# Per-block spectrum waits, an early exponential table, and tiles moved within two attentions

## The edit

`signal_spectrum` waits for the copy of the block that each matmul reads, where it waited for the last copy ahead of all. In the first attention row 0 gets two `gh` tiles, the other `gh` and `ph` tiles stand one row earlier, the last row gets `ga` 0, and `ga` 1 to 4 take the places behind; the ScalarE sigmoids of `gh` stay behind row 7. In the latent attention `kn` 4 to 7 move from ahead of the `on` sums into rows 0 to 3, and the `nb` matmuls behind the first two scores. ScalarE and VectorE follow, and ScalarE runs one small exponential ahead of each attention. Two `turned_hi` and two `turned_lo` steps move later.

```diff
+BESIDE_ATTENTION = [[("gh", 0), ("gh", 1)]] + [[("gh", n)] for n in range(2, KT)] + [[("ph", n)] for n in range(KT)] + [[("ga", 0)]]
-BESIDE_ATTENTION = [[("gh", n)] if n < KT else [("ph", n - KT)] for n in range(H * NT)]
+for _n in range(4):
+    BESIDE_LATENT[_n] = [("kn", 4 + _n)]
-BEFORE_HEAD_NORM = [(1,), (2,), (3, 4), (5,), (6, 7)]
+BEFORE_HEAD_NORM = [(2,), (3,), (4,), (5,), (6, 7)]
...
# TensorE, signal_spectrum
                         ps = take("us", l, o, n)
+                        pe.wait_ge(*read("ut", l, o, r))
                         mm(ps[:, 0:512], dft[:, 4 * part + r, :], uN[:, r, :], start=True,
                            stop=True).then_inc(filled("us", l, o, n), 1)
...
-                    pe.wait_ge(*read("ut", l, o, 3))
                     signal_spectrum(o)
...
# TensorE, first attention
-                    if n == KT:
-                        pe.wait_ge(*after("zh_used", l, 3))
                     for g, j in BESIDE_ATTENTION[n]:
+                        if (g, j) == ("ph", 0):
+                            pe.wait_ge(*after("zh_used", l, 3))
                         tile(g, j)
...
-                tile("ga", 0)
+                tile("ga", 1)
                 values(H - 1)
...
# TensorE, latent attention
-                for h in range(4, MH):
-                    tile("kn", h)
                 row_sums(("on", l), [onsq[:, h, :] for h in range(H)], [("on_sq", l, h) for h in range(H)])
                 for h in range(4, MH):
                     values_tile(h)
-                for h in range(H):
+
+                def head_norm(h):
                     ps = take("nb", l, h)
-                    if h == 0:
-                        pe.wait_ge(*after("on_inv", l))
+                    pe.wait_ge(*after("on_inv", l))
                     broadcast(ps, h, 0).then_inc(filled("nb", l, h), 1)
...
+                    if h >= 4 and i == 0:
+                        pe.wait_ge(*read("kn", l, h))
...
                 mscores(*todo[0])
                 mscores(*todo[1])
+                for h in range(H):
+                    head_norm(h)
...
# ScalarE, first attention
+                link(a(small[:, 60:61], small[:, 4:5], ACT.Exp))
...
-                    if n < KT:
-                        for g, j in BESIDE_ATTENTION[n]:
+                    for g, j in BESIDE_ATTENTION[n]:
+                        if g != "ph":
                             keep(g, j)
...
-                keep("ga", 0)
+                keep("ga", 1)
...
# ScalarE, latent attention
-                for h in range(4, MH):
-                    keep(("kn", l, h), kn[:, h, :])
-                    turned_hi(h - 2)
+                turned_hi(2)
+                turned_hi(3)
                 row_root(("on", l), row_q, P)
+                link(a(small[:, 60:61], small[:, 4:5], ACT.Exp))
                 for h in range(4, MH):
                     keep(("vv", l, h), vn[:, h, :])
-                    if h < 6:
-                        turned_hi(h + 2)
+                    turned_hi(h)
...
+                act.wait_ge(*full("nb", l, H - 1))
                 mexps(*todo[0])
                 mexps(*todo[1])
...
-                        keep((g, l, j), (zm if g == "mz" else zg)[:, j, :])
+                        keep((g, l, j), {"mz": zm, "gz": zg, "kn": kn}[g][:, j, :])
...
# VectorE, first attention
                     weigh(h, i)
-                    if n >= KT:
-                        j = n - KT
+                    for g, j in BESIDE_ATTENTION[n]:
+                        if g != "ph":
+                            continue
                         dve.wait_ge(*full("ph", l, j))
                         dve.wait_ge(*after("gh_sig", l, j // 4))
...
# VectorE, latent attention
-                for h in range(H):
+
+                def norm_head(h):
+
                     dve.wait_ge(*full("nb", l, h))
...
-                turned_lo(6)
-                turned_lo(7)
...
                         mlogits(*todo[n + 2])
+                    if n < 2:
+                        norm_head(2 * n)
+                        norm_head(2 * n + 1)
+                    if n in (4, 5):
+                        turned_lo(n + 2)
```

More of the change, by code:

```diff
@@ L129, in psum_plan @@
             jobs += [("wt", l, h, i)] + ([("o", l, h - 1)] if i == 0 and h else [])
-        jobs += [("ga", l, 0), ("o", l, H - 1)]
+        jobs += [("ga", l, 1), ("o", l, H - 1)]
         for h in range(H):
@@ L152, in psum_plan @@
             jobs += [(g, l, j) for g, j in BESIDE_STATE[ck]]
-        jobs += [("kn", l, h) for h in range(4, MH)] + [("on", l)]
-        jobs += [("vv", l, h) for h in range(4, MH)] + [("nb", l, h) for h in range(H)]
+        jobs += [("on", l)]
+        jobs += [("vv", l, h) for h in range(4, MH)]
         todo = [(h, i) for h in range(MH) for i in range(NT)]
         for n, (h, i) in enumerate(todo):
-            jobs += ([("ms", l, h, i), ("ms", l, *todo[1])] if n == 0 else [])
+            jobs += ([("ms", l, h, i), ("ms", l, *todo[1])] + [("nb", l, j) for j in range(H)] if n == 0 else [])
             jobs += ([("ms", l, *todo[n + 2])] if n + 2 < len(todo) else [])
```

## What the kernel has to compute

```python
# first block, per layer
p = softmax(q @ k.T + rel_bias)                  # 4 heads, two maps each, 512 x 512
w = p[:, :, 0] - lam * p[:, :, 1]
o = rms_norm(w @ v, subln) * (1.0 - lam_init)
y_a = o * silu(z_a)
z = fft_long_conv(hv, filt[:, 0], bias0) * hx1   # order 0
z = fft_long_conv(z, filt[:, 1], bias1) * hx2    # order 1
y_h = z * silu(z_h)
m = sigmoid(g_a) * (y_a @ w_pa) + sigmoid(g_h) * (y_h @ w_ph)
x = x + rms_norm(m @ w_out, post_norm)

# second block, per layer
o_a = rmsnorm(gated_delta_rule(q, k, v, g, beta), gain) * silu(gz)
kv = rmsnorm(mkv) @ w_ukv                        # 8 heads: keys 128, values 128
s = (q_n @ k_n.T + q_r @ k_r.T) * scale          # causal, blocks of 128 queries
o_b = softmax(s) @ v * silu(mz)
x = x + concat(o_a, o_b, o_c) @ w_out
```

## Baseline

| | before |
|---|---|
| median of 3 runs | 2280.62 us (2279.13 to 2281.84) |
| profiled execution: its own time, its span | 2279.09 us, 2276.9 us |
| PE busy | 2136.1 us, 94% |
| DVE busy | 1329.5 us, 58% |
| ACT busy | 912.6 us, 40% |
| chain that ended last | PE 71%, DVE 24%, ACT 3%, issue 2% |
| `us` matmuls of order 0, layer 0 (line 677), start and length | 130.36, 6.88 us |
| TensorE's turn of the first row of the first attention, layer 0 (line 748) | at 281.69, x4 1.09 us |
| the same turn of the next row | at 290.45, x4 0.60 us |
| its first turn of the latent attention, layer 0 (line 1007) | at 1422.35 |

### One profiled run, no edit

One profiled execution on the slowest core, in us unless ns is written; L12 is line 12 of the kernel. 1 busy time (PEld: TensorE's weight loads), 2 busy tenths in 40 slices (PEclk: granted clock), 3 DMA queues, 4 the chain that ended last, 5 costly groups with the idle time before them and its releaser, 6 DMA issues.

```text
span 2276.9 us, 25109 instructions
## 1 busy us (share of the span) xinstructions
PE 2136.1 (94%) x9528; PEld 1569.0 (69%) x9528; DVE 1329.5 (58%) x1954; ACT 912.6 (40%) x1426; POOL 625.9 (27%) x282
## 2 busy tenths in 40 slices
PE   8999999998999999997998999899989899989997
PEld 5777764665777764665766866677767578767775
DVE  6787744537787844547589734434165987244342
ACT  5422354433422354433564233445235633244441
POOL 2233320332233330333332300124433322002252
PEclk9999999998999999998998999999989999999998
DMA  6312321422312321322221012113332200111132
GB/s 232 116 60 98 107 65 56 139 84 83 116 57 101 107 69 52 120 83 96 77 66 56 10 47 75 38 56 107 94 110 77 74 29 19 47 47 47 56 111 83
DMA packets 48048, 180.23 MB, mean 79 GB/s; under 512 B 5555, under 2 KB 6451, under 8 KB 46521
## 3 DMA queue, kind: packets, MB, share of 16 engines
q1 hardware_dynamic: 47800, 178.49, 24.3%
q10 hardware_dynamic: 128, 0.13, 0.0%
HBM read 163.92 MB, written 14.68 MB: 78 GB/s over the span
## 4 chain that ended last, share of the span: by engine, by line
PE 71%; DVE 24%; ACT 3%; issue 2%; DMA 1%; SPq 0%; DVEq 0%; ACTq 0%
PE bank L566 12%; PE bank L575 11%; PE bank L580 11%; PE bank L658 5%; PE bank L802 4%; PE bank L670 2%; PE bank L1014 2%; PE bank L994 1%; PE bank L677 1%; PE bank L741 1%; PE bank L815 1%; DVE rs L1592 1%; PE bank L755 1%; DVE arena L1736 1%; DVE arena L1740 1%
## 5 line engine op out<-in xcount | busy, mean ns | idle before, releaser
L2207 POOL TENSOR_TENSOR w_lo<-wraw,w_hi 128x1024 fp32r<-128x1024 f32 (+1 forms) x222 | 549.4, 2476 | 1483.2 <-ACT w_hi L1080 1483.2
L1080 ACT ACTIVATE w_hi<-wraw 128x1024 fp32r<-128x1024 f32 (+1 forms) x222 | 233.7, 1053 | 691.2 <-PE bank L580 441.7
L566 PE MATMUL bank<-h_hi,w_hi 128*128 128x512 f32 (+1 forms) x1584 | 416.3, 405 | 8.7 <-ACT w_hi L1080 7.6
L575 PE MATMUL bank<-h_lo,w_hi 128*128 128x512 f32 (+1 forms) x1584 | 395.3, 392 | 0.2
L580 PE MATMUL bank<-h_hi,w_lo 128*128 128x512 f32 x1552 | 383.5, 389 | 0.0
L566 PEld LDWEIGHTS bank<-h_hi,w_hi 128*128 128x128 f32 (+1 forms) x1584 | 297.8, 191 | 107.6 <-issue 45.2
L575 PEld LDWEIGHTS bank<-h_lo,w_hi 128*128 128x128 f32 (+1 forms) x1584 | 298.3, 188 | 66.8 <-DVE h_lo L1597 1.7
L580 PEld LDWEIGHTS bank<-h_hi,w_lo 128*128 128x128 f32 x1552 | 290.1, 187 | 61.8
L658 PE MATMUL bank<-arena,wdir 128*128 128x512 f32 x256 | 114.3, 598 | 0.0
L802 PE MATMUL bank<-arena,wdir 128*128 128x512 f32 x208 | 97.8, 605 | 0.5 <-DMA wdir<-in_w_direct 0.3
L1592 DVE RECIPROCAL rs<-rs 128x512 f32<-128x512 f32 x17 | 57.0, 3353 | 69.3 <-ACT rs L1123 69.2
(11 more groups left out here) (350 smaller groups left out, 3322.5 us busy)
## 6 DMA issues: line engine op xcount, KB each, us to landing
wraw<-in_w_split SPq DMA_DIRECT2D x220, 512.0 KB, 3.5
wdir<-in_w_direct SPq DMA_DIRECT2D x44, 512.0 KB, 3.5
x_park<-arena SPq DMA_DIRECT2D x3, 2048.0 KB, 6.3
arena<-x_park SPq DMA_DIRECT2D x3, 2048.0 KB, 7.9
hg_park<-arena SPq DMA_DIRECT2D x2, 2048.0 KB, 8.8
arena<-hg_park SPq DMA_DIRECT2D x2, 2048.0 KB, 8.8
arena<-bias_rows SPq DMA_DIRECT2D x2, 1792.0 KB, 7.2
arena<-in_xT SPq DMA_DIRECT2D x2, 1024.0 KB, 7.1
```

Of the source, the lines that this page charges most:

```text
L566: mm(ps[0:wd, 0:S], hi[:, k, :].bitcast(F32R), h_hi[:, k, :].bitcast(F32R), start=k == 0 and not begun, stop=False)
L575: ins = mm(ps[0:wd, 0:S], hi[:, k, :].bitcast(F32R), h_lo[:, k, :].bitcast(F32R), start=False, stop=bool(parts) and k == KT - 1)
L1080: a(w_hi[:, n % 2, 0:f].bitcast(F32R), wraw[:, n % 2, 0:f], ACT.Copy).then_inc(hi_done, 1)
L2207: nc.gpsimd.tensor_tensor(w_lo[:, n % 2, 0:f].bitcast(F32R), wraw[:, n % 2, 0:f], w_hi[:, n % 2, 0:f], ALU.subtract).then_inc(lo_done, 1)
```

## Timing with the edit

New time over old: 0.9984, so close to no change.

| | before | after |
|---|---|---|
| median | 2280.17 us (20 runs, 2274.12 to 2282.25) | 2275.57 us (20 runs, 2273.93 to 2277.94) |
| ratio | | 0.9984, 95% interval 0.9977 to 0.9991 |
| profiled execution: own time, span | 2279.09, 2276.9 us | 2275.97, 2273.8 us |
| PE busy | 2136.1 us | 2134.9 us |
| DVE, ACT busy | 1329.5, 912.6 us | 1331.9, 913.7 us |

The change made the kernel 4.6 us faster by the medians, 2 to 5 us by the interval of the ratio. The forecast was 9.4 us and a time of 2271.

What follows compares the result with a forecast made beforehand. TensorE, busy 94% of the span, leads the chain, so only its waits and the slow matmuls behind them can be won. The terms 6.8 - 1.4 + 4.0 make 9.4 us, so 2271 us, between 2264 and 2278.

Steps and rivals of the forecast that it cites:

- the first attention's part: First attention, both layers: wins 4.1 us a layer at the first turn, loses 4.8 us a layer later; together 1.4 us lost.
- The latent term: Latent attention: some 6.5 us a layer of softmax-weight waits covered by key tiles, less new waits; net 2 us a layer.
- the new wait: First attention: VectorE's multiply in row 7 waits for the gate sigmoids, logits behind it; TensorE waits 3.4 us a layer.
- the term for the slow matmuls that go with a wait: First attention: slow matmuls counted within 4.1 us a layer won, and 1.4 us of them within 4.8 us lost.
- Spectrum: forecast 6.8 us: Second transform of each layer: a wait per block starts TensorE after the first copy, 3.4 us a layer, gain 6.8 us.
- new waits of 1.3 and 2.7 us: Latent attention: without key tiles ahead, TensorE meets the squares and later the 3.34 us reciprocal, waiting 1.3 and 2.7 us.

## Review

### Why the prediction missed

**The main cause: the first attention's part costs about 6 us, where the forecast had it cost 1.4.** The part is the second gate tile in row 0, the tiles moved one row earlier, and the early exponential ahead of the attention. Without it the change makes the kernel 10.9 us faster than before (ratio 0.9955, 0.9938 to 0.9971); with it, 4.6 us (0.9984, 0.9977 to 0.9991). The forecast for the rest, spectrum and latent attention, was 10.8 us together, and 10.9 were measured. That match is partly luck. In the trace of the kernel with these two parts, the spectrum gave 6.2 us at its places, the latent attention 3.0, and another 1.6 us are slow matmuls behind the first attention's first turn, which layer 0 had before and did not have here. The latent term was also added up wrongly: its parts, 6.5 less 1.3 and 2.7 us, make 2.5 us a layer, not 2.

**The mechanism of the new wait was as forecast.** The prediction said that VectorE's multiply of the projection tile, one row earlier, waits for the gate sigmoids with the next logits behind it, and that TensorE then waits 3.4 us before row 8's turn. The trace shows 3.61 us in both layers, with VectorE standing 4.83 us at the multiply. With only that multiply put one row later, nothing else changed, the wait fell to 0.17 us and the kernel took 2265.56 us, 14.1 us less than before and about 9.5 us faster than the changed kernel by the two gains over before (14.1 and 4.6). With the sigmoids one row earlier instead, 1.59 us of the wait stayed, as row 8's exponentials then stood behind the sigmoids and two table loads, and the kernel was 11.1 us faster than before.

**The step that failed is the term for the slow matmuls that go with a wait.** The prediction took such matmuls as certain on both sides. It counted 4.1 us a layer as won at the first turn of the first attention, 2.5 us of wait and 1.6 us of slow matmuls, and 4.8 us a layer as lost before row 8's turn, 3.4 us of wait and 1.4 us of slow matmuls. The trace of before has the slow matmuls of the first turn in layer 0 only, where the four transposes took 1.09 us. In layer 1 the same wait was followed by full speed (TensorE's timeline of before):

```profile
794.47 0.63 PE L748 MATMUL bank<-con,arena 128*128 128x128 f32 x4 [2.47 <-DVE arena L1790]
```

Four traced kernels have this wait, each in two layers: the kernel before, the one with the spectrum's part alone, the one with the latent part alone, and the one with both. Slow matmuls followed it in two of the eight places. The new wait of 3.61 us stands in both layers of the changed kernel and of the kernel with the attention's part alone, and slow matmuls followed it in all four places. In layer 0 of the changed kernel the eight behind it took 5.29 us instead of 3.60; in layer 1 (its timeline):

```profile
855.03 1.09 PE L750 MATMUL bank<-con,arena 128*128 128x128 f32 x4 [3.61 <-DVE arena L1795]
855.90 4.86 PE L757 MATMUL bank<-arena 128*128 128x512 f32 x8
```

So slow matmuls won 1.6 us in one layer (forecast: 3.2 in two) and cost 1.7 us in each (forecast: 1.4). Up to the end of its tiles the attention lost 1.4 us in layer 0 and 2.9 in layer 1, 4.4 us together, where 1.4 were forecast. Of these 3.0 us the slow matmuls make 2.2, and the new waits, 3.6 us instead of 3.4, another 0.4. A further 1.5 us was lost right behind the attention, as told below.

The granted clock of TensorE in the trace of before, from 281 to 286 us and 290 to 295 (columns: stretch, length, busy time of PE, PEld, DVE, ACT and POOL with instructions, PEclk, DMA share, GB/s):

```profile
281.00:286.00 5.00, 4.31 (x13) 2.33 (x14) 1.55 (x5) 2.67 (x6) 2.34 (x1) 0.66 0.04 3
290.00:295.00 5.00, 5.00 (x24) 3.44 (x23) 2.52 (x9) 3.77 (x7) 2.40 (x1) 1.00 0.00 0
```

and in the changed kernel behind the new wait:

```profile
342.00:349.00 7.00, 6.74 (x16) 2.70 (x16) 0.81 (x2) 1.84 (x4) 0.00 (x0) 0.76 0.00 0
```

0.66 and 0.76 are means over both levels. In the first stretch TensorE had stood idle for 2.47 us, ran at 1.2 GHz and then at 2.4. In the second it had stood idle for 3.61 us, ran the four transposes still at 2.4 GHz (0.63 us), then fell to 1.2 and rose again. In this case one and the same wait of 2.47 us had slow matmuls and did not. The Trainium skill, "TensorE: Matmul & The Clock Gate", in its part on the HAM clock gate, says of a kernel's start that the number of slow matmuls varies from run to run; the traces here agree, and show it in mid kernel.

**A term that the prediction did not have.** In layer 0, TensorE waits 1.2 us for a chunk of `pa` weights, and over the `pa` tiles the lead over the kernel before shrinks from 1.71 to 0.24 us. The queue of transfers had stood 7.3 us for the last head's output before it could issue the 2 MB input copy (3.3 us before the change), at 434.39 us, just as the `pa` tiles began at 434.75; before the change it issued the copy at 432.18, 4.3 us ahead of them. The output is late, it seems, because one more gate tile now stands ahead of the first two head norms: the first one starts on VectorE at 407.84 us where it started at 404.05, and the four follow each other with 0.86 us between them. All four traced kernels with the attention's part have this wait (1.1 to 1.4 us), and none of the four without it has. The order of the gate tiles was not put back alone, so the link from there to the wait is argued and not shown.

**Spectrum: forecast 6.8 us, right in mechanism and nearly in size.** With a wait per block, the inverse transform of order 1 started 3.1 us earlier in each layer. Alone, this edit made the kernel 3.9 us faster (ratio 0.9977, 0.9966 to 0.9987). The trace of that run shows 6.2 us won at the place, and 3.1 us lost in the latent attention of layer 0, which the edit doesn't touch. Of the 3.1 us a layer, some 1.7 are slow matmuls, and these are not certain either: in the three traced kernels that keep the old wait of 2.29 us, it was followed by slow matmuls in five of six places (8.8 us for sixteen), and in the sixth they took 7.13 us.

**Latent attention: forecast 4.0 us, with new waits of 1.3 and 2.7 us.** The trace has 1.50 us for the squares, 0.69 for the copy of the last values tile, which was not forecast (the four `nb` matmuls, 1.20 us, stood between that tile and the scores before), and 2.12 for the broadcast rows, in both layers. TensorE's timeline of the changed kernel, layer 0:

```profile
1395.83 3.59 PE L826 MATMUL bank<-arena,onecol 128*4 128x512 f32 x8 [1.50 <-ACT arena L1495]
1399.36 7.41 PE L817 MATMUL bank<-wdir,arena 128*128 128x128 f32 x64
1407.46 0.49 PE L996 MATMUL bank<-arena 128*128 128x128 f32 x2 [0.69 <-ACT arena L1347]
...
1410.95 1.66 PE L809 MATMUL bank<-rows,sel 36*128 36x512 f32 x4 [2.12 <-DVE rows L1922]
...
1414.63 3.62 PE L804 MATMUL bank<-arena,wdir 128*128 128x512 f32 x4
1418.04 0.36 PE L1009 MATMUL bank<-con,arena 128*128 128x128 f32 x1
```

The wait of 4.6 us before the first turn (1009) is gone. But behind the wait of 2.12 us the clock fell, and the first key tile took 3.62 us where the next took 1.88. Up to the first gate tile of row 4 this trace gives 0.2 us in layer 0 and 3.2 us in layer 1. Two small remainder steps, moved on VectorE into rows 4 and 5, lengthen the wait of row 6 from 1.50 to 2.22 us, and in layer 0 the granted clock from 1441 to 1447 us was 0.72 where it had been 1.00. Over the whole latent attention layer 0 loses 2.1 us (a lead of 1.74 at 1392.28, 0.40 us behind at 1537.91), and layer 1 gives 3.1. The four other traced kernels with this part gave between -2.1 and 0.0 us in layer 0, and 3.0 or 3.1 in layer 1. With this part alone the kernel was 4.8 us faster (0.9978, 0.9969 to 0.9988); its trace has 3.0 us at the place, all in layer 1, and 3.3 us in slow matmuls that waits outside the edit did not have. An expectation of 1 us, formed after the result from one pair of traces, was wrong: a single pair of traces holds a few microseconds of clock by chance.

**The early exponential table** goes with the gate tile, and its share was not measured alone. In the latent attention its load, 1.28 us, stands at 1400.96, when TensorE has 5.8 us of values tiles still to run. The Trainium skill, "ScalarE: Activation LUTs", section "What ACT_TABLE_LOAD costs", gives 1283 ns for the load, which agrees with the 1.28 us here, and another 1.38 us for a drain. The rows of the changed kernel show none, and by them a switch costs 1.3 us here: the load at 334.67 is followed by the sigmoid at 335.97, and it follows a copy that ended at 334.66.

### What to carry to other kernels

When a tile is moved to cover a wait, follow every engine that consumes what the tile pushes aside. Here covering 2.5 us on TensorE pushed a VectorE operation that waits for ScalarE ahead of two logits, and made a longer wait eight rows further on. An operation that nobody is waiting for goes behind the one on the critical loop, or a row later; that move was worth about 9.5 us, twice the gain of the whole change. Count the wait and the slow matmuls behind it apart: the first was nearly the same in every trace here, the second was not. So below half a per cent take the size from medians, with their intervals, and the cause from the place in the trace.

### What the runs showed of the hardware

A wait of TensorE of 2.47 us, at the same place, was followed by matmuls at half speed in two of eight places (four transposes in 1.09 us) and not in the other six (0.63 us); a wait of 3.61 us was followed by them in four of four, and one of 1.59 us in none of two. Stages that no edit touched so differed by 1.5 us and more between traces: 32 matmuls of the delta rule in layer 0 took 5.79 us in the chain of before and 4.20 in that of after. The kernel with the attention's part alone spread over 12 us, more than the 7 us of the kernel before on the same chip.
